# Norm and transposes of each tile inside the expert stages, closing norm at the end of each tile of the last one

**Profile.** How to read it: one execution, slowest core, us unless ns; L and a number is a source line. 1 busy time by engine, 2 the same in 40 slices (tenths; PEclk the granted TensorE clock), 3 DMA queues, 4 the chain that set the end, 5 groups by cost and what they waited for, 6 DMA issues and landing times. The chain is left out here.

```text
span 5239.5 us, 42457 instructions
## 1 busy us (share of the span) xinstructions
PE 4404.9 (84%) x12718; PEld 2130.9 (41%) x12718; DVE 2952.8 (56%) x6296; ACT 1811.5 (35%) x5187; POOL 1604.7 (31%) x1414
## 2 busy tenths in 40 slices
PE   8699967887788888888888888699868888888886
PEld 1266446643333333333333333355534333333332
DVE  0244069932666666666666665313636666666664
ACT  0121023311344444444444444203414444444443
POOL 0000045500344444444444444000014444444442
PEclk9899989998899999999999999899979999999999
DMA  7411100033999999999999999410159999999998
GB/s 295 164 49 60 70 9 1 1 137 145 367 420 420 419 416 415 417 413 415 413 418 414 417 410 417 161 56 2 53 227 420 420 420 419 417 417 413 417 413 342
DMA packets 221724, 1534.98 MB, mean 293 GB/s; under 512 B 25646, under 2 KB 26414, under 8 KB 52654
## 3 DMA queue, kind: packets, MB, share of 16 engines
q0 software_dynamic: 184320, 1342.26, 62.1%
q1 hardware_dynamic: 37180, 190.08, 9.5%
HBM read 1507.83 MB, written 24.41 MB: 292 GB/s over the span
## 5 line engine op out<-in xcount | busy, mean ns | idle before, releaser
L978 PE MATMUL ps<-pe_ring,pe_diag 128*128 128x512 f32 x5120 | 2491.4, 622 | 500.3 <-ACT pe_diag L1032 493.8
L939 POOL DMA_INDIRECT pe_ring<-in_peer_uv,pe_ids x1280 | 1378.1, 1077 | 2749.3 <-PE ps L978 1758.9
L1130 DVE CUSTOM_DVE_ANT_0 pe_ring<-pe_ring,pe_h 128x1024 f32<-128x1024 f32 x1280 | 1567.9, 1225 | 1109.8 <-DMA pe_ring<-in_peer_uv,pe_ids 1109.8
L978 PEld LDWEIGHTS ps<-pe_ring,pe_diag 128*128 128x128 f32 x5120 | 921.5, 194 | 1927.4 <-ACT pe_diag L1032 1120.0
L1024 ACT ACTIVATE pe_act<-pe_dot 128x1 f32<-128x1 f32 x1280 | 259.7, 203 | 1751.3 <-DVE pe_dot L1130 1750.3
L1032 ACT ACTIVATE pe_diag<-ident,pe_weight 128x128 f32<-128x128 f32 x1280 | 513.8, 401 | 41.8
L1028 ACT ACTIVATE pe_weight<-pe_act,pe_gates 128x1 f32<-128x1 f32 x1280 | 377.4, 295 | 46.4
L950 PE MATMUL ps<-wq,hT_p 128*128 128x256 f32 x1280 | 293.5, 383 | 32.3 <-PEq L74 32.3
L950 PEld LDWEIGHTS ps<-wq,hT_p 128*128 128x128 f32 x1280 | 245.6, 192 | 98.3 <-issue 68.3
L340 PE MATMUL ps<-y 128*128 128x512 f32 (+1 forms) x768 | 253.9, 490 | 7.2 <-DMA y<-in_w_xbc 7.2
L495 ACT ACTIVATE sc_w<-sc_seg,sc_ncs 128x128 f32<-128x128 f32 x384 | 119.1, 390 | 241.4 <-DVE sc_seg L688 241.3
(11 more groups left out here) (198 smaller groups left out, 3780.1 us busy)
## 6 DMA issues: line engine op xcount, KB each, us to landing
ada_w<-in_ada_w SPq DMA_DIRECT2D x24, 2048.0 KB, 7.9
pe_ring<-in_peer_uv,pe_ids POOLq DMA_INDIRECT x1280, 15.4
y<-in_w_xbc SPq DMA_DIRECT2D x24, 512.0 KB, 3.3
ip_wz<-in_w_z SPq DMA_DIRECT2D x4, 2048.0 KB, 8.5
so_w<-in_ssd_out_w SPq DMA_DIRECT2D x4, 2048.0 KB, 21.1
n_x<-x_scratch SPq DMA_DIRECT2D x16, 512.0 KB, 9.4
ap_w<-in_w_qk SPq DMA_DIRECT2D x16, 512.0 KB, 3.2
z_scratch<-ip_zs SPq DMA_DIRECT2D x24, 256.0 KB, 2.0
```

Of the source, the lines that this page charges most:

```text
L939: pool.indirect_dma_start(out=ring[:, n % SLOTS, :], out_offset=None, in_=ins[f"peer_uv{layer}"], in_offset=bass.IndirectOffsetOnAxis(ap=i ...
L978: mm = nc.tensor.matmul(k.ps[:, 3 + 2 * (t % 2) + b, :], diag[:, n % NDIAG, :], ring[:, n % SLOTS, D + b * BANK:D + (b + 1) * BANK], start ...
L1130: V.tensor_tensor_reduce(out=ring[:, n % SLOTS, 0:D], in0=ring[:, n % SLOTS, 0:D], in1=h[:, t % 2, :], scale=1.0, scalar=0.0, op0=ALU.mult ...
```

**Timings so far.**

| what | value |
|---|---|
| median of three runs | 5239.16 us (5239.06 to 5251.18) |
| profiled execution, its own time | 5241.36 us |
| its span in the profile | 5239.5 us |
| busy: TensorE / VectorE / ScalarE / GpSimd | 84% / 56% / 35% / 31% of the span |
| L978, adding experts, 5120 matmuls | 2491.4 us busy, 622 ns each |
| L1130, dots with h, 1280 | 1567.9 us busy, 1225 ns each; 1109.8 us idle before, released by the gather |
| L939, gathers, 1280 | 15.4 us median from issue to landing |
| L950, projecting the queries, 1280 matmuls | 293.5 us busy, 383 ns each |
| L256, transposes of the norm stages, 176 shown | 38.1 us busy, 401 ns each |
| L208, squares of the norm stages, 22 | 23.1 us busy, 1051 ns each |

**Computes.**

```python
def rmsnorm(x, g):
    y = xf * lax.rsqrt(jnp.mean(xf * xf, axis=-1, keepdims=True) + EPS)
    return (y * g.astype(jnp.float32)).astype(x.dtype)
...
def modulate(x, g, shift, scale):
    return rmsnorm(x, g) * (1.0 + scale) + shift
...
def peer_ffn(h, w_q, sub_keys, u_tab, v_tab):
    q = (h @ w_q).reshape(bsz, length, PEER_HEADS, 2, PEER_DKEY // 2)
    s = jnp.einsum('blhcd,hcnd->blhcn', q, sub_keys).astype(jnp.float32)
    s_top, i_top = lax.top_k(s, PEER_TOPK)
    ...
    best_s, best_pos = lax.top_k(cand_s, PEER_TOPK)
    best_i = jnp.take_along_axis(cand_i, best_pos, axis=-1)
    gate = jax.nn.softmax(best_s, axis=-1)
    ...
    def expert_block(args):
        hb, ib, gb = args
        act = jax.nn.gelu(jnp.einsum('btd,bted->bte', hb, u_tab[ib]), approximate=False)
        return jnp.einsum('bte,bted->btd', gb * act, v_tab[ib])
...
        x = x + g2 * peer_ffn(modulate(x, norm_ffn_g[i], sh2, sc2), peer_q_w[i], peer_keys[i], peer_u[i], peer_v[i])
...
    return rmsnorm(x, final_norm_g)
```

**Modification.** Both norm stages ahead of the expert stages, the copy of h in HBM and the final stage are gone. The expert stage loads its own weights, one head at a time, norms tile 0 at its start, and norms and turns tile t + 1 in fixed places among the experts of tile t: the square in unit 2, the root and scaling in unit 3, the transposes and copies in unit 4. x has two buffers. In the last layer the output norm of tile t - 1 is done in units 0 and 1 of tile t, and after the last expert for the last tile. The attention's norm stage is as before.

```diff
-def peer_stage(k, layer, tiles, hT, wq, keys, src, dst):
+def peer_stage(k, layer, tiles, src, dst, final):
...
-            sp.dma_start(iota[:], ins["iota"].partition_broadcast(P)).then_inc(iota_in, 16)
-            load_h(0)
-            load_h(1)
-            sp.dma_start(x[:], src[0]).then_inc(x_in, 16)
+            load_x(0)
+            sp.dma_start(gain[:], ins["norm_ffn_g"][layer].partition_broadcast(P)).then_inc(gain_in, 16)
+            load_mods(0)
+            for head in range(PH):
+                at = slice(head * KD * 2 * P, (head + 1) * KD * 2 * P)
+                sp.dma_start(wq[:, at], ins["peer_q_w"][layer][:, at]).then_inc(wq_in[head], 16)
+                if head == 0:
+                    sp.dma_start(keys[:], ins["peer_keys"][layer]).then_inc(keys_in, 16)
+                    sp.dma_start(iota[:], ins["iota"].partition_broadcast(P)).then_inc(iota_in, 16)
+            load_x(1)
             load_g2(0)
+            if final:
+                sp.dma_start(fg[:], ins["final_norm_g"].partition_broadcast(P)).then_inc(fg_in, 16)
             for t in range(tiles):
...
-                if t + 2 < tiles:
-                    load_h(t + 2)
+                if t + 2 < tiles:
+                    sp.wait_ge(stored[t % 2], (t // 2 + 1) * 16)
+                    load_x(t + 2)
+                if t == LAT - 2 and tiles > LAT:
+                    sp.wait_ge(h_ready, LAT)
+                    load_mods(LAT)
...
+            def turn_h(t, half):
+                pe.wait_ge(h_ready, t + 1)
+                if 2 * t + half >= 1:
+                    pe.wait_ge(hT_ready, 2 * t + half)
+                for j in range(4):
+                    kt = 4 * half + j
+                    mm = nc.tensor.transpose(k.ps[:, 7, j * P:(j + 1) * P], h[:, t % 2, kt * P:(kt + 1) * P], k.ident[:])
+                mm.then_inc(h_turned, 1)
...
+                    if i % PH == 4 and t + 1 < tiles and e in (2, 5):
+                        turn_h(t + 1, (e - 2) // 3)
...
+                if final and i % PH == 1 and t:
+                    take_final_root(t - 1)
+                if i % PH == 3 and t + 1 < tiles:
+                    take_root(t + 1)
                 for e in range(E):
                     expert(i * E + e)
+                    if final and i % PH == 0 and t and e == 8:
+                        square_out(t - 1)
+                    if i % PH == 2 and t + 1 < tiles and e == 8:
+                        square(t + 1)
+                    if i % PH == 4 and t + 1 < tiles and e in (4, 7):
+                        read_hT(t + 1, (e - 4) // 3)
...
+            if final:
+                square_out(tiles - 1)
+                take_final_root(tiles - 1)
...
+                    if final and t and unit == 0 and e == 12:
+                        final_mean(t - 1)
+                    if final and t and unit == 1:
+                        if e == 3:
+                            final_invert(t - 1)
+                        if e == 4:
+                            final_scale(t - 1)
+                    if t + 1 < tiles:
+                        if unit == 2 and e == 12:
+                            mean(t + 1)
+                        if unit == 3 and e == 2 and t + 1 == LAT:
+                            scale_gain(1)
+                        if unit == 3 and e == 4:
+                            invert_root(t + 1)
+                        if unit == 3 and e == 6:
+                            scale_h(t + 1)
+                        if unit == 3 and e == 8:
+                            shift_h(t + 1)
...
-                norm_stage(k, src, layer, ins["norm_ffn_g"][layer], 3, 4, tiles, hT, True, ahead)
-                k.end_stage()
-                peer_stage(k, layer, tiles, hT, wq, keys, src, dst)
-                k.end_stage()
-        final_stage(k, x4, out)
-        k.end_stage()
+            peer_stage(k, layer, tiles, src, dst, layer == 1)
+            k.end_stage()
```

More of the change, by code:

```diff
@@ L58, in __init__ @@
         self.mods = scratch("mods", [2, NT, 6 * D])
-        self.h = scratch("h_scratch", [NT, P, D])
         self.z = scratch("z_scratch", [4, NT, P, BANK])
-        self.xs = [scratch(f"x_scratch{i}", [NT, P, D]) for i in range(4)]
+        self.xs = [scratch(f"x_scratch{i}", [NT, P, D]) for i in range(3)]
         self.passed = {e: self.sem(f"{e}_passed") for e in ("pe", "dve", "act", "pool", "sp")}
@@ L885, in peer_stage @@
         dot, act_out, weight = sb("pe_dot", [P, 2, E]), sb("pe_act", [P, 2, E]), sb("pe_weight", [P, 2, E])
-        h = sb("pe_h", [P, 2, D])
+        wq, keys = sb("pe_wq", [P, PH * KD * 2 * P]), sb("pe_keys", [P, HC * NKEYS])
+        h, hT = sb("pe_h", [P, 2, D]), sb("pe_hT", [P, 2, KD, P])
+        gain, sc, sh = sb("pe_gain", [P, D]), sb("pe_sc", [P, D]), sb("pe_sh", [P, D])
+        ss, sd, rs = sb("pe_ss", [P, 2]), sb("pe_sd", [P, 2]), sb("pe_rs", [P, 2])
         diag = sb("pe_diag", [P, NDIAG, P])
-        total, x, g2 = sb("pe_total", [P, D]), sb("pe_x", [P, D]), sb("pe_g2", [P, D])
+        total, x, g2 = sb("pe_total", [P, D]), sb("pe_x", [P, 2, D]), sb("pe_g2", [P, D])
+        if final:
+            fg = sb("pe_fg", [P, D])
+            fss, fsd, frs = sb("pe_fss", [P, 2]), sb("pe_fsd", [P, 2]), sb("pe_frs", [P, 2])
         iota_in = k.sem("pe_iota_in")
@@ L896, in peer_stage @@
         diag_ready, total_read = k.sem("pe_diag_ready"), k.sem("pe_total_read")
-        h_in, x_in, g2_in = [k.sem(f"pe_h_in{s}") for s in range(2)], k.sem("pe_x_in"), k.sem("pe_g2_in")
-        out_ready, stored = k.sem("pe_out_ready"), k.sem("pe_stored")
+        wq_in, keys_in = [k.sem(f"pe_wq_in{head}") for head in range(PH)], k.sem("pe_keys_in")
+        x_in, g2_in, gain_in, mod_in = [k.sem(f"pe_x_in{s}") for s in range(2)], k.sem("pe_g2_in"), k.sem("pe_gain_in"), k.sem("pe_mod_in")
+        squared, meaned, rooted, rs_ready = k.sem("pe_squared"), k.sem("pe_meaned"), k.sem("pe_rooted"), k.sem("pe_rs_ready")
+        sc_ready, h_scaled, h_ready = k.sem("pe_sc_ready"), k.sem("pe_h_scaled"), k.sem("pe_h_ready")
+        h_turned, hT_ready = k.sem("pe_h_turned"), k.sem("pe_hT_ready")
+        out_ready, stored = k.sem("pe_out_ready"), [k.sem(f"pe_stored{s}") for s in range(2)]
+        if final:
+            fg_in, f_squared, f_meaned, f_rooted = k.sem("pe_fg_in"), k.sem("pe_f_squared"), k.sem("pe_f_meaned"), k.sem("pe_f_rooted")
+            frs_ready, finished = k.sem("pe_frs_ready"), k.sem("pe_finished")
         dotted, gelued, weighted = k.sem("pe_dotted"), k.sem("pe_gelued"), k.sem("pe_weighted")
@@ L906, in _, with load_x, load_mods @@
         def _(sp):
[L907 to L910, removed]
+            def load_x(t):
+                sp.dma_start(x[:, t % 2, :], src[t]).then_inc(x_in[t % 2], 16)
+            def load_mods(t):
+                sp.dma_start(sc[:], k.mods[layer, t, 4 * D:5 * D].partition_broadcast(P)).then_inc(mod_in, 16)
+                sp.dma_start(sh[:], k.mods[layer, t, 3 * D:4 * D].partition_broadcast(P)).then_inc(mod_in, 16)
@@ L919, in _ @@
+            load_x(1)
             load_g2(0)
+            if final:
+                sp.dma_start(fg[:], ins["final_norm_g"].partition_broadcast(P)).then_inc(fg_in, 16)
             for t in range(tiles):
[L921 to L926, removed]
+                if final:
+                    sp.wait_ge(finished, t + 1)
+                    sp.dma_start(dst[0, t * P:(t + 1) * P, :], x[:, t % 2, :]).then_inc(stored[t % 2], 16)
+                else:
+                    sp.wait_ge(out_ready, t + 1)
+                    sp.dma_start(dst[t], x[:, t % 2, :]).then_inc(stored[t % 2], 16)
+                if t + 2 < tiles:
[4 more added lines that the diff above has]
+                    load_mods(LAT)
+                if t == LAT - 1 and tiles > LAT:
@@ L927, in _ @@
                     load_g2(LAT)
-                if t + 2 < tiles:
-                    load_h(t + 2)
+            for q_ in range(2):
+                sp.wait_ge(stored[q_], tiles // 2 * 16)
         @block.gpsimd
@@ L945, in project @@
                 t, head = u // PH, u % PH
+                if u < PH:
+                    pe.wait_ge(wq_in[head], 16)
+                if head == 0:
+                    pe.wait_ge(hT_ready, 2 * (t + 1))
                 if u >= 1:
@@ L949, in project @@
                     at = head * (KD * 2 * P) + kt * 2 * P
-                    mm = nc.tensor.matmul(k.ps[:, 0, 0:2 * P], hT[:, kt, t * P:(t + 1) * P], wq[:, at:at + 2 * P],
+                    mm = nc.tensor.matmul(k.ps[:, 0, 0:2 * P], hT[:, t % 2, kt, :], wq[:, at:at + 2 * P],
                                           start=kt == 0, stop=kt == KD - 1)
@@ L964, in score @@
                 pe.wait_ge(qT_ready, u + 1)
+                if u == 0:
+                    pe.wait_ge(keys_in, 16)
                 if u >= 1:
@@ L981, in add_expert @@
                 mm.then_inc(summed, 1)
+            def turn_h(t, half):
[6 more added lines that the diff above has]
+                mm.then_inc(h_turned, 1)
```

(83 more changed lines are left out.)

**Forecast.** The prediction took the DMA engines to limit the expert loop (share 1.01 at 416 GB/s). Gains of 28 and 21 us ahead of the experts, 16 at the end and 5 inside sum to 70 off 5239: 5169 us, range 5150 to 5188.

**Effect.** The edit saved 1.5% of the run time.

The changed kernel takes 5165.65 us (median of four runs, 5159.52 to 5171.32) against 5240.81 us for the kernel before; the ratio is 0.9852 with a 95% interval of 0.9833 to 0.9872. That is 75 us faster. 5169 us had been forecast, with a range of 5150 to 5188.

What follows compares the result with a forecast made beforehand.

Steps and rivals of the forecast that it cites:

- The stretches ahead of the experts: Last add before each expert stage to its first MAX8: 32 us instead of 60.5 and 53, gaining 28 and 21 us.
- The part with the rows of the first h: Ahead of the first MAX8: first tile's h finished 19.4 us after the previous stage's last add, as in the old kernel.
- The end: After the last expert stage's last add: one tile's square, root, scale and store, about 8 us instead of 23.7, 16 gained.
- The loop: Inside the expert loop: six loads of h go, one pair of modulation loads comes, about 5 us gained.
- the weights that arrive behind the first ranking: At the expert stage's start: weights other than the first head arrive behind, before their heads; no cost was counted.
- The way to the other side: In the loop: new waits and table switches drain the ring, ten tiles lose about 10 us each, about 5269 us; slower 0.02.
- the long stretches: Ahead of the experts: most of 60.5 and 53.0 us is six (four) tiles' norm, stores, wait for all weights, barrier.

**Why the prediction was right.**

The main cause of the outcome: the DMA engines, which set the pace of both expert loops (DMA share 1.01 at 416 GB/s), have less to move and stand still less. The three stretches outside the loops went from 60.5, 53.0 and 24.9 us to 29.7, 29.6 and 9.5, which is 69.7 of the 77.1 us that the changed parts give. With the changed kernel's order undone alone (all eight heads of weights awaited before the first projection) the time rose by 33 us with the same bytes. With 21.0 MB of copies added that nothing waits for, it rose by 51 us with the same path to the first ranking. So time ahead of the first ranking and bytes that move beside the gathers both count.

**The stretches ahead of the experts.** The prediction said 60.5 and 53.0 us would become 32, since the first ranking then needs one normed tile, one head of weights and the keys: 28 and 21 us. Measured are 29.7 and 29.6 us, gains of 30.9 and 23.4. The part with the rows of the first h was close: its last add ended 18.2 us after the add of the stage before, instead of the 19.4 taken over from the old stage. From there to the first MAX8 it was 11.5 us, where 12 had been estimated. The wait for all weights, put back alone, gave back 16.4 and 16.7 us of these gains. The other 14.4 and 6.7 us go with the norm of five and three more tiles, the stores of h, the barrier and their traffic, and no run separates these. That the stores counted is seen in SyncE's waits at the end of the old norm stage, in the kernel before (us in total, times, longest):

```profile
SPq L199 <- DMA keys<-in_peer_keys: 10.0, 1, 10.0
SPq L162 <- DMA h_scratch<-n_x: 7.3, 1, 7.3
```

In the second layer the two are 11.6 and 4.9 us.

**The end.** About 8 us instead of 23.7, counted from the end of the last add, gives 16; from the start of that add it went from 24.9 to 9.5, 15.4 us. With the closing stage put back alone the time rose by 13.5 us, and the 24.9 us came back in its trace.

**The loop.** The prediction had six loads of h fewer and one pair of modulation loads more, 5 us gained. This term was too small: the two loops together gained 7.4 us. It missed that the second tile's x, loaded inside the loop before, is now issued ahead of the first ranking too, right behind the weights: SyncE issues four loads of x in the first loop instead of five, and two in the second instead of three. At the prediction's 1.26 us each these are another 2.5 us, an estimate, and 7.5 us in all. Single executions differ about as much: the first loop took 1971.9 to 1974.4 us in four kernels that move nearly the same bytes in it.

The prediction also put the weights that arrive behind the first ranking at nothing, without a reason. That came out by luck. They land while the first unit is ranked, a time that it did not name: there the DMA share had been 0.04 for 10 us and is now 0.86 (0.00 and 0.92 in the second layer). The 7.2 MB more that move there would cost some 17 us at the loop's rate, an estimate from 416 GB/s. With all weights awaited first the loops took 1972.2 and 1317.9 us, so letting weights arrive late costs them 2.2 and 0.4 us at most.

**The way to the other side.** The prediction's way to a slower kernel was that each tile drains the ring, 10 us apiece. It did not happen: the loop's DMA share stayed at 1.01, and with the square, scaling, shift, transposes and copies done twice for each tile after the first the kernel took 5161 us, no more than with them once. That run added no waits and no table loads; that these do not drain the ring either is read from the loops, which got shorter by 4.9 and 2.5 us with them, as much as the bytes alone give.

**What the prediction named too narrowly.** It explained the long stretches by the norm of all tiles, their stores, the wait for all weights and a barrier, and so as a path. They were also traffic: 20.9 MB moved in the stretch ahead of the first MAX8 in the first layer, against 9.6 MB in the changed kernel, where some 3.5 MB of the difference move during the first ranking instead. An estimate of the split for the two layers: the 15.7 MB that vanish there, at the 2.3 us per MB which the added copies cost, are 36 us of 61.7; the other 26 us are DMA idle time that went. The windows give nearly the same: idle time (one minus the DMA share, times the length) in the stretch ahead of the first MAX8 and the 10 us behind it falls from 18.1 to 6.7 us in the first layer and from 18.5 to 5.5 in the second, 24 us in all. The price was measured with copies from HBM to HBM beside the gathers; that it holds for loads and stores ahead of the first ranking as well, no run tested by itself.

**What to carry to other kernels.**

When a loop runs at the DMA limit, as this one does, count for each change two things: the bytes it removes from the whole stage, at the loop's rate, and the time in which the DMA engines are idle around the loop. A separate stage that stores a tile only for the next stage to load it paid both here. Some 9 us of norm per tile, spread over engines with slack, could be moved into the loop without making it longer, and the loads that the loop needs late found room where the DMA engines had stood still until the first addresses were ranked.

**What was not expected of the hardware.**

The profiled execution of the changed kernel lost 8.9 us in code that is the same in both kernels. Nearly all of it is one group of 96 small matmuls in the projection ahead of the scan. Windows over just that group, first in the kernel before:

```profile
500.95:511.72 10.77, 10.77 (x97) 10.77 (x97) 5.16 (x5) 1.53 (x2) 2.64 (x4) 1.00 0.01 2
```

and in the kernel after:

```profile
497.44:515.86 18.42, 18.42 (x96) 18.42 (x97) 5.16 (x5) 1.53 (x2) 2.64 (x4) 0.56 0.00 1
```

The granted clock was 1.00 (2.4 GHz) in one execution and 0.56, for the most part the lower level of 1.2 GHz, in the other: 7.7 us. Ahead of the group TensorE did the same in both: a run of 64 projecting matmuls in 20.81 us and a wait of 0.96 us for ScalarE. The profiled executions of all four kernels made from the changed one (all weights awaited first, copies added, the norm's work doubled, the closing stage put back) had the same 0.96 us wait; between the same two marks the group took 10.8 us in each, as before. The four times of the changed kernel, 5159.5, 5160.7, 5170.6 and 5171.3, lie in two pairs some 11 us apart; whether this clock makes the pairs is open, as only one execution of each kernel is profiled.

The loops moved 413 to 417 GB/s. The Trainium skill, "DMA: Bandwidth & Descriptors", section "Specifications", has about 358 GB/s of HBM per core, which is a stack's 716 GB/s divided between two cores, and a fabric ceiling of 435 GB/s. For this program on one core the measurement decides: its loops run above that share and 4 to 5% below the ceiling.

Square roots in the loop cost ScalarE few table loads: the lines of the exponential and of Gelu, between which it switched already, have 78 loads each, as before, and the 14 roots of the expert stages add 8 and 4 of 1283 ns.

```profile
L1066 ACT ACT_TABLE_LOAD x78 | 100.1, 1283 | 1.4
L1073 ACT ACT_TABLE_LOAD x78 | 100.1, 1283 | 1.4
L1092 ACT ACT_TABLE_LOAD x8 | 10.3, 1283 | 0.1
L1107 ACT ACT_TABLE_LOAD x4 | 5.1, 1283 | 0.1
```

These are lines of the groups of ScalarE in the kernel after: count, busy us, mean ns, idle before.
